# Attention head-pair chains in twos, later rotations, two first down tiles halved together, in a two-layer decoder trunk

## The edit

In attention's slots the chains stand in twos at steps 1 and 2, 5 and 6, 9 and 10, with the third and fourth `proj` and the third `ms` ahead of the first up step; the nine rotations stand at steps 1, 2, 5, 6, 9, 10, 13, 14 and 15, none ahead of the up steps. GELU runs in batches of three and one at steps 3, 4, 7, 8 and 11 where it ran in threes at steps 3, 6 and 9. The second `ms` takes bank 7. In every slot the first two down tiles run as `down0` 0, `down0` 1, `down` 0, `down` 1. The loads of x are put ahead of the third down tile's first half; they went four units behind the last GELU.

```diff
--- before.py
+++ after.py
@@ -174,9 +174,9 @@
         return ([("proj", s, t, n)] if n < NCH else []) + ([("ms", s, t, n - 1)] if 0 <= n - 1 < NCH else []) + (
             [("rot", s, t, n - 2)] if 0 <= n - 2 < NCH else [])
     plan[-1] = [("rope", s, t), ("proj", s, t, 0), ("vproj", s, t), ("proj", s, t, 1), ("ms", s, t, 0), ("ms", s, t, 1),
-                ("proj", s, t, 2), ("rot", s, t, 0)]
-    for i in range(9):
-        plan[i] = chain(3 + i)
+                ("proj", s, t, 2), ("proj", s, t, 3), ("ms", s, t, 2)]
+    for i, step in enumerate((1, 2, 5, 6, 9, 10, 13, 14, 15), 1):
+        plan[step] = [("rot", s, t, i - 1)] + chain(3 + i)[:2 if i <= 5 else 1 if i == 6 else 0]
     jobs = jobs_in_twos(t)
     steps = [NPAIR - 1] + [k / 2 for k in range(2 * NPAIR, 2 * 32)]
     values = []
@@ -247,9 +247,11 @@
             order += plan[step]
             if ffn and step < NPAIR:
                 order.append(("up", s, l, t, step))
-                if batch == 3 and step <= 9:
-                    if step % 3 == 0 and step > 0:
+                if batch == 3 and step <= 11:
+                    if step % 4 == 3:
                         order.append(("gelu", s, l, t, (step - 3, step - 2, step - 1)))
+                    elif step % 4 == 0 and step > 0:
+                        order.append(("gelu", s, l, t, (step - 1,)))
                 elif batch == 1 and step in (6, 7, 14, 15, 21, 22):
                     pass
                 elif batch == 1 and step in (8, 16, 23):
@@ -259,9 +261,11 @@
                 if step == NPAIR - 1:
                     order.append(("gelu", s, l, t, (step,) if batch == 1 else (step - 1, step)))
             elif ffn:
-                order.append(("down0", s, l, t, step - NPAIR))
+                first, second = {NPAIR: (("down0", 0), ("down0", 1)), NPAIR + 1: (("down", 0), ("down", 1))}.get(
+                    step, (("down0", step - NPAIR), ("down", step - NPAIR)))
+                order.append((first[0], s, l, t, first[1]))
                 order += plan.get(step + 0.5, [])
-                order.append(("down", s, l, t, step - NPAIR))
+                order.append((second[0], s, l, t, second[1]))
             else:
                 order += plan.get(step + 0.5, [])
             if ffn and l == 0 and step > NPAIR:
@@ -283,8 +287,7 @@
             squares, norm, products = head_of(nxt[0], nxt[1], nxt[2])
             head += squares + norm + products
             if nxt[0] == "r" and k > 0:
-                at = max(i for i, u in enumerate(order) if u[0] == "gelu")
-                order.insert(at + 4, ("xload", nxt[1], nxt[2]))
+                order.insert(order.index(("down0", s, l, t, 2)), ("xload", nxt[1], nxt[2]))
         tail = list(plan[32])
         body = merge(head, tail)
         squares = []
@@ -772,9 +775,10 @@
                 i.then_inc(bank_full[7])
             elif kind == "ms":
                 _, s, t, n = u
-                bk = take(6, u)
+                b = 7 if n == 1 else 6
+                bk = take(b, u)
                 pe.wait_ge(qsq_full, nth[("proj", s, t, n)] + 1)
-                pe.matmul(bk, bones_bf, head_s[n % 5]["qsq"], start=True, stop=True).then_inc(bank_full[6])
+                pe.matmul(bk, bones_bf, head_s[n % 5]["qsq"], start=True, stop=True).then_inc(bank_full[b])
             elif kind == "rot":
                 _, s, t, n = u
                 bk = take(7, u)
```

## What the kernel has to compute

```python
def conv_ffn(hn, w_up, conv_w, conv_b, w_down):            # D 1024, D_FF 3072
    up = causal_depthwise_conv(hn @ w_up, conv_w, conv_b)  # width 3
    gate, val = jnp.split(up, 2, axis=-1)
    return (jax.nn.gelu(gate) * val) @ w_down

def shared_kv(h, kv_norm, w_k, w_v, k_norm, positions):
    hn = rms_norm(h, kv_norm)
    k = (hn @ w_k).reshape(bsz, s, N_KV_HEADS, HEAD_DIM)   # 2 heads of 64
    k = rope_partial(rms_norm(k, k_norm), positions)
    v = (hn @ w_v).reshape(bsz, s, N_KV_HEADS, HEAD_DIM)
    return k, v

def swa_layer(hn, k, v, positions, w_q, q_norm, sinks, w_o):
    q = (hn @ w_q).reshape(bsz, s, N_HEADS, HEAD_DIM)      # 16 heads of 64
    q = rope_partial(rms_norm(q, q_norm), positions)
    return banded_sink_attention(q, k, v, sinks) @ w_o     # window and block 128
...
    for layer in range(DEPTH):                             # x: 16 x 2048 x 1024
        if layer == 0:
            h = h + recurrent_block(rms_norm(h, a_norm[0]), ...)
        else:
            h = h + swa_layer(rms_norm(h, b_norm[0]), k_sh, v_sh, ...)
        h = h + conv_ffn(rms_norm(h, f_norm[layer]), ...)
```

## The kernel as it stood

| what | value |
| --- | --- |
| time, median of 3 runs | 3725.38 us (3719.61 to 4017.09) |
| profiled execution, its time; its span on core 3 | 3719.23 us; 3717.7 us |
| PE busy | 3313.2 us, 89% |
| DVE, ACT, POOL busy | 2166.8 us (58%), 1945.0 us (52%), 1479.8 us (40%) |
| ACT table loads | 113, 1283 ns each |
| granted TensorE clock of the cores | 0.956 to 0.961 |
| chain of waits that ended last | PE 62%, DVE 14%, issue 9%, ACT 6%, DMA 5% |

### One profiled run, no edit

The page is one execution under the profiler, slowest core; times in us unless marked ns, Lnnn a source line. Parts: engine busy times, 40 slices in busy tenths (PEclk is TensorE's granted clock), DMA queues, the critical chain, the costliest instruction groups (busy, mean ns, idle before and its releaser), DMA issues.

```text
span 3717.7 us, 57968 instructions; the slowest of 8 cores (3694.8 to 3717.7 us)
## 1 busy us (share of the span) xinstructions
PE 3313.2 (89%) x15640; PEld 1458.5 (39%) x15640; DVE 2166.8 (58%) x3013; ACT 1945.0 (52%) x3798; POOL 1479.8 (40%) x1631
## 2 busy tenths in 40 slices
PE   5498889879989989989998998999998999898999
PEld 2143334324434434433444434443443444343444
DVE  4376383643856738374683855647286583736554
ACT  2456265543644836555482654646465373655543
POOL 2748533454342623233262451423245162332332
PEclk8799999989999999999999999999999999999999
DMA  7579743785454433333443433333344443333344
GB/s 210 182 246 309 254 148 133 248 303 180 144 167 141 151 123 119 104 119 127 138 153 142 144 135 111 120 120 123 128 143 146 141 143 135 109 110 118 117 139 142
DMA packets 176121, 573.09 MB, mean 154 GB/s; under 512 B 20546, under 2 KB 28738, under 8 KB 169666
## 3 DMA queue, kind: packets, MB, share of 16 engines
q1 hardware_dynamic: 166594, 535.83, 43.8%
q10 hardware_dynamic: 9216, 33.56, 2.4%
HBM read 498.93 MB, written 70.39 MB: 153 GB/s over the span
## 4 chain that ended last, share of the span: by engine, by line
PE 62%; DVE 14%; issue 9%; ACT 6%; DMA 5%; POOL 3%; ACTq 0%; DVEq 0%; SPq 0%; POOLq 0%
PE psum L737 22%; PE psum L752 16%; PE psum L721 3%; DVE agv L1178 3%; PE psum L702 3%; DVE acc L1135 3%; PE psum L710 3%; PE psum L763 3%; PE psum L834 2%; DVE fxn L1090 2%; PE psum L792 2%; POOL actb L1380 1%; PE psum L694 1%; ACT ra L975 1%; PE psum L812 1%
## 5 line engine op out<-in xcount | busy, mean ns | idle before, releaser
L737 PE MATMUL psum<-fxn,wup 128*128 128x512 bf16 x6144 | 1391.1, 383 | 69.7 <-DVE agv L1182 32.4
L737 PEld LDWEIGHTS psum<-fxn,wup 128*128 128x128 bf16 x6144 | 600.6, 99 | 834.3 <-issue 148.4
L996 ACT ACTIVATE agv<-psum,ffnc 128x512 f32<-128x512 f32 x768 | 590.3, 782 | 470.0 <-PE psum L737 400.7
L752 PE MATMUL psum<-actb,wd 128*128 128x512 bf16 x3072 | 725.3, 391 | 45.7 <-POOL actb L1380 37.6
L1178 DVE SCALAR_TENSOR_TENSOR agv<-psum,ffnc,agv 128x511 f32<-128x511 f32 x768 | 570.6, 743 | 196.5 <-ACT tails_f L1000 177.2
L1182 DVE SCALAR_TENSOR_TENSOR agv<-psum,ffnc,agv 128x510 f32<-128x510 f32 x768 | 574.5, 748 | 81.6 <-DVE agv L1178 2.3
L1380 POOL TENSOR_TENSOR actb<-agv 128x512 bf16<-128x512 f32 x384 | 511.8, 1345 | 163.9 <-ACT agv L1011 123.6
L1082 DVE TENSOR_TENSOR h<-psum,h 128x512 f32<-128x512 f32 x256 | 176.8, 691 | 533.9 <-PE psum L752 357.5
L752 PEld LDWEIGHTS psum<-actb,wd 128*128 128x128 bf16 x3072 | 296.1, 100 | 461.3 <-issue 150.1
L1366 POOL TENSOR_TENSOR agv<-agv,hal 128x4 f32<-128x4 f32 x288 | 67.4, 234 | 756.1 <-DVE agv L1178 719.0
L1258 POOL TENSOR_SCALAR xt<-h,gains_s 128x512 f32<-128x512 f32 x48 | 90.7, 1890 | 484.1 <-ACT lrstd L865 239.5
(11 more groups left out here) (111 smaller groups left out, 3736.2 us busy)
## 6 DMA issues: line engine op xcount, KB each, us to landing
wup<-w_up_b SPq DMA_DIRECT2D x336, 512.0 KB, 3.5
wd<-w_down_b SPq DMA_DIRECT2D x112, 768.0 KB, 4.9
stage<-w_up SPq DMA_DIRECT2D x48, 1024.0 KB, 10.2
w_up_b<-wup SPq DMA_DIRECT2D x48, 512.0 KB, 10.8
stage<-w_down SPq DMA_DIRECT2D x32, 768.0 KB, 8.8
lw<-w_in_b SPq DMA_DIRECT2D x77, 256.0 KB, 2.8
lw<-w_gate_b SPq DMA_DIRECT2D x77, 256.0 KB, 4.0
lw<-w_out_b SPq DMA_DIRECT2D x56, 352.0 KB, 6.1
```

Of the source, the lines that this page charges most:

```text
L737: i = pe.matmul(bk, w[:, k, g, :], f_xn[:, k, :], start=k == 0, stop=k == KD - 1)
L752: i = pe.matmul(ps[b], wd_s[n % 2][:, k, :], actb[:, k, :], start=k == 0, stop=k == NPAIR - 1)
L996: act.activation(out=acc[:, g, :], in_=ps[b], func=AF.Identity, bias=ffnc[:, l, ch, 3:4], scale=ffnc[:, l, ch, 2:3]).then_inc(facc_full)
```

## Timing with the edit

About level: a run takes 0.47% less time than it did.

The changed kernel takes 3702.99 us, beside 3719.61 us for the kernel before in the same series (medians of five executions each); the ratio is 0.9953, 95% interval 0.9939 to 0.9967. The profiled execution took 3699.25 us, and its slowest core spans 3697.7 us. So it is faster by 0.47%, half of the forecast's 0.95%.

The account below looks back on a forecast made before the run. TensorE, busy for 89% of the span, was taken to bound the kernel; 48 (chains) + 24 - 39 (halves, loads and casts) = 33 us less, about 3690 us, 1% faster, range 3645 to 3730 us.

Parts of the forecast that it names:

- The chains: Attention's slots: up starts some 2 to 3 us earlier and a projection's wait goes; 6 us a slot, 48 us gained.
- The projection's wait: Attention's slots: the third GELU batch's table switch holds back a projection's bank, 2.6 us a slot; spread chains should remove it.
- The halves: First down tiles, nine slots without attention: about 24 of 37.6 us of GELU-product waits go; late weights and additions cost 39.
- the gap of 2.4 us a slot: Third down tile's weights: half a tile, 2.7 us, covers a 4.9 us load; about 2.4 us in nine slots, 22 us lost.
- The 17 us for competing x loads and for casts: Down tiles: 17 us more lost where x loads at the same time (three slots) and where weights are still cast.
- The named way to a slower kernel: Weights some 8 us late in every slot, 5 us stalls in 17, lower clock, up still waiting: about 3765 us; slower 0.02.
- The added table loads: Attention's slots: the two added table loads a slot fall into slack, so no cost was counted.

## Review

### Why the prediction was right on direction and range, and wrong on where the time came from

The forecast was 3690 us, 1% less; the change took 3702.99, 0.47% less (ratio 0.9953). The direction and the range held. That the sum came as near as it did is luck: a gain of 15 to 19 us that it did not contain stands in for the one that the chains lost.

**The main cause: the loads of x.** Moving the loads of x alone, in the kernel before, gave a ratio of 0.9959, as much as the whole change; putting them back in the changed kernel gave 3711 and 3715 us beside 3711 to 3717 for the kernel before. In three attention slots ScalarE held the four loads between the last GELU and an Exp. It waited there for GpSimd's last product and issued for 1.79 us, so in the slot looked at TensorE waited 5.98 us for the masked scores and ran the next twelve down matmuls in 4.47 us, where the twelve ahead of the wait had taken 2.76. With the loads behind, the wait is 2.11 us. The prediction spoke of the x loads only as transfers that compete with weights; that they are also work in ScalarE's order, with a wait in front, was the step that it missed. With them alone moved, the cores' spans fell by 19 us in the mean of the traces; the ratio makes it 15.

**The chains: 48 us forecast, some 6 us measured.** The forecast had up start earlier in each of eight attention slots, the projection's wait vanish, and VectorE and ScalarE stay below TensorE's pace. The first of these happened: the stretch ahead of up shortened by 43.5 us, 5.4 a slot (up starts 5.1 us before the last normalised tile, where the forecast hid 2 to 3). The projection's wait fell from 20.6 to 12.7 us and did not vanish. The step that failed is the last one. Steps 12 to 16 of the same slots lengthened by 35.4 us, and the other up steps by 1.8. Rotations stood there in three steps in a row (13, 14, 15), right behind a GELU batch, with one PSUM bank between them. On average there was room: VectorE was busy for 72.8 of 88 us (1602 to 1690) in the up steps of one such slot. But the batch's late products held up ScalarE for 2.06 us, that held up VectorE, and a rotation in TensorE's order passed it on as a wait of 2.92 us. With these rotations at steps 16, 18 and 20 the same hold-up of ScalarE cost TensorE 0.93 us, steps 12 to 16 lost 4.9 us in all, and the kernel took 3673.12 us, ratio 0.9889; of these 30.5 us 16.0 came back as longer steps behind, 8.5 more went in the down tiles, and the cores' spans fell by 23.0 us beside the changed kernel. With two of the three GELUs of step 11 put ahead of that step's up unit instead (3687.78 us, one time), 19.2 us of the loss stayed. So the place of the rotations is what most of the chains' gain was lost to, and the GELU batch feeds it.

**The halves: 24 us gained and 39 lost, forecast; neither at that size, measured.** The mechanism was as forecast: the waits for GELU products fell from 37.6 to 24.5 us, and those for down weights rose from 5.4 to 22.3 us, since a buffer can be refilled only when its tile has ended and half a tile covers less of the load. But both terms were too large. They were counted for nine slots without attention, where the schedule has eight (the first slot has no FFN), and the gap of 2.4 us a slot is 2.2 by its own figures (4.9 less 2.7). In those slots the first two down tiles changed by 1.8 us in sum. The 17 us for competing x loads and for casts were mis-sized too: with x loads the two tiles changed by less than 2.2 us in each of the three slots concerned. In attention's slots, where the forecast put the price at nothing, the halves may have one: with the two tiles one after the other again those tiles took some 10 us less on the cores compared, the cores' mean span was 3681 us instead of 3687, and the ratio of the times stayed 0.9954. What the halves cost over the whole kernel is open. The named way to a slower kernel, a stall of 5 us in 17 slots, did not come (11 waits, one of 5.0 us, 22.3 in all); its 3765 us is 40 us above the kernel before, where 5 us in 17 slots make 85.

**The added table loads** (129 for 113, 1283 ns each) showed in no stretch of their own, as forecast; their price was not measured by itself.

### What to carry to other kernels

A transfer issued from a compute engine is work in that engine's order: read what waits in front of it and what stands behind it, not only its bandwidth. A change that removes a wait at the front of a stretch is judged at the end of that stretch; cut both traces at the same units and add up, since here 43.5 us were won and 37.2 given back within the same eight slots. Average room on an engine does not carry a row of small units that share one bank with a batch just ahead: set them apart and further behind the batch (here both were done at once). And a term that looks like nothing in the median time can still show in the spans of the cores, as with the halves.

### What the runs showed of the hardware

The granted clock after a short wait of TensorE was not the same for the same wait. In one attention slot of the changed kernel, after 2.11 us of waiting for masked scores, eleven matmuls took 2.54 us; in the same slot of the kernel with two of the three GELUs of step 11 put ahead of that step's up unit, the same wait was followed by eleven matmuls in 4.67 us. The stretches of that place, engine by engine (busy us and instructions of PE, PEld, DVE, ACT, POOL, then the granted clock, the DMA share and GB/s), first in the changed kernel (core 2), then with the GELUs ahead (core 6):

```profile
1703.00:1708.00 5.00, 3.09 (x14) 1.09 (x12) 2.05 (x3) 4.82 (x7) 3.27 (x4) 1.00 0.00 0
1708.00:1714.00 6.00, 5.47 (x36) 2.32 (x38) 0.85 (x2) 2.39 (x7) 1.86 (x4) 1.00 0.01 3
```

```profile
1696.00:1701.50 5.50, 3.21 (x19) 1.25 (x17) 1.69 (x3) 4.51 (x8) 3.92 (x5) 0.93 0.00 0
1701.50:1709.00 7.50, 7.17 (x29) 2.48 (x28) 0.42 (x1) 1.78 (x4) 1.23 (x2) 0.59 0.01 2
```

The clock stayed at its upper level (2.4 GHz) in the first and stood near the lower (1.2 GHz) for most of the second. In this slot that is 2.1 us more for the same matmuls. Summed over the eight attention slots, the first two down tiles took 10.1 us longer with the GELUs ahead; that the clock is the cause in all of them is not shown, and what decided between the two levels is open.
